# A decoder trunk on eight cores: 1/sqrt from ScalarE, another order of reads around the chunk splits, keys ahead of queries, and squares added up on GpSimd

### Which function is being tuned?

```python
u = rms_norm(h, norm_mix[0])
a = u @ w_in + b_in;  a = a[..., :d] * sigmoid(a[..., d:])       # 1024 -> 2048 -> 1024
c = depthwise_conv_31_taps(a);  c = silu(layer_norm(c, ln_g, ln_b))
h = h + c @ w_out + b_out
h = h + (silu(n @ w_gate) * (n @ w_up)) @ w_down                 # n = rms_norm(h, norm_ffn[0]), 2816 wide
k, v = split(rms_norm(h, kv_norm) @ w_kv);  k = rms_norm(k per head)
q = rms_norm(rms_norm(h, norm_mix[1]) @ w_q per head)
h = h + softmax_with_sink(q k^T / 8, window 128 + 16 meta) v @ w_o
h = h + (silu(n @ w_gate) * (n @ w_up)) @ w_down                 # n = rms_norm(h, norm_ffn[1])
```

### What was edited?

**1/sqrt.** ACT's function is `Abs_reciprocal_sqrt` in place of `Sqrt`; DVE's reciprocal goes, at all seven norms. The refinement by three DVE instructions stays.

**Convolution's output.** ACT makes the high halves too, one tile behind its SiLU; DVE makes the low halves (POOL did), and splits chunk C_CO + 1 in two parts, one ahead of the norm and one behind the eight tiles.

**Squares.** Three buffers. POOL adds the squares of tiles 0 to 5 of each norm into `sq_sum`; PE sums `sq_sum`, tile 6 and tile 7, so three sums a norm. For the first norm all three stand ahead of the last tile of the first gate-and-up chunk; for the second, `sq_sum` and tile 6 stand behind the last output tile of w_down.

**A turn of gate and up.** Both `low_half` copies are read first, ahead of `hi(c)`; on DVE `lo(c)` stands last.

**Keys and values.** The keys' norm goes ahead of the queries' copy; the first four scores go ahead of the queries' norm, the last six parts of the values behind all scores; `v_sb` is scaled behind the first half of the probabilities.

```diff
+SQS, SQ_ADDED = 3, 6
...
             def h_square(n):
                 act.wait_ge(h_done, n + 1)
-                if n >= 2:
-                    act.wait_ge(h_sum, n - 1)
-                act.activation(sq[:, n % 2, :], h[:, n % KT, :], ACT.Square).then_inc(hsq_done, 1)
+                if n >= SQS:
+                    act.wait_ge(*sq_read(n - SQS))
+                act.activation(sq[:, n % SQS, :], h[:, n % KT, :], ACT.Square).then_inc(hsq_done, 1)
...
-                act.activation(dst, sums, ACT.Sqrt, bias=eps).then_inc(root_ready, 1)
+                act.activation(inverse_of(sums), sums, ACT.Abs_reciprocal_sqrt, bias=eps).then_inc(root_ready, 1)
...
+            def conv_high(k):
+                act.wait_ge(u_done, k + 1)
+                act.activation(conv_hl[:, k, 0, :], ubuf[:, k % 4, :], ACT.Copy).then_inc(ahi_done, 1)
...
             for f in range(FT):
                 low_half(O_GU0 + 2 * f)
-                if f == 0:
-                    low_half(O_GU0 + 1)
+                low_half(O_GU0 + 2 * f + 1)
                 hi(C_GU0 + f + AHEAD)
...
                 if f >= 1:
-                    low_half(O_GU0 + 2 * f + 1)
                     hid_high(f - 1)
...
+            def add_squares(norm):
+                for m in range(1, SQ_ADDED):
+                    pool.wait_ge(hsq_done, norm * KT + m + 1)
+                    if m == 1 and norm:
+                        pool.wait_ge(h_sum, 1)
+                    if m >= 2:
+                        pool.wait_ge(sq_added, norm * (SQ_ADDED - 1) + m - 1)
+                    pool.tensor_tensor(sq_sum[:, :], sq[:, (norm * KT) % SQS, :] if m == 1 else sq_sum[:, :],
+                                       sq[:, (norm * KT + m) % SQS, :], ALU.add).then_inc(sq_added, 1)
...
             for f in range(FT):
                 if f >= 1:
                     gate_sum(f)
+                    up_sum(f)
                 dve.wait_ge(gs_sum, f + 1)
                 dve.tensor_tensor(gs[:, :], gs[:, :], rb[:, 0:T2], ALU.mult).then_inc(gs_done, 1)
-                lo(C_GU0 + f + AHEAD)
+                dve.wait_ge(us_sum, f + 1)
+                dve.tensor_tensor(hm[:, f % 3, :], hm[:, f % 3, :], rb[:, 0:T2], ALU.mult).then_inc(us_done, 1)
                 if f >= 1:
                     hid_product(f - 1)
-                    up_sum(f)
...
+                lo(C_GU0 + f + AHEAD)
...
-                if j >= 1:
-                    sum_square(2 * j - 2)
-                    sum_square(2 * j - 1)
...
-                if k == FT - 1 and m >= 1:
+                if k == FT - 1 and m == KT - 1:
+                    sum_added(1)
                     sum_square(KT + m - 1)
...
-            values_product(range(0, 2))
+            values_product(range(0, 1))
             turn_stage(S_Q)
-            values_product(range(2, 4))
+            values_product(range(1, 2))
+            pe.wait_ge(q_copied, 1)
+            pe.wait_ge(kt_done, 1)
+            for u in range(PER):
+                scores(u)
             q_norm_sums()
-            pe.wait_ge(kt_done, 1)
-            for u in range(UNITS):
+            for u in range(PER, UNITS):
                 scores(u)
-                if u == UNITS // 2 - 1:
-                    values_product(range(4, 6))
-            values_product(range(6, KT)).then_inc(products, 1)
+            values_product(range(2, KT)).then_inc(products, 1)
```

More of the change, by code:

```diff
@@ L309, in like, with inverse_of @@
             return buf[:, 0:ap.shape[1]]
+        def inverse_of(sums):
+            n = sums.shape[1]
+            return inv_buf[:, 2 * T2:2 * T2 + n] if n == UNITS else inv_buf[:, 0:n]
         def col(name, i):
@@ L315, in gcol, with sq_read @@
             return gain[:, PARS[name] + i:PARS[name] + i + 1]
+        def sq_read(n):
+            norm, m = n // KT, n % KT
+            if m < SQ_ADDED:
+                return sq_added, norm * (SQ_ADDED - 1) + max(m, 1)
+            return h_sum, norm * (KT - SQ_ADDED + 1) + 2 + m - SQ_ADDED
         def tapw(ct, w):
@@ L505, in _ @@
                     splits += 1
-            load_table(ACT.Sqrt)
+            load_table(ACT.Abs_reciprocal_sqrt)
             for half in range(2):
@@ L519, in _ @@
                                bias=col("ln_b", k)).then_inc(u_done, 1)
-            load_table(ACT.Sqrt)
+                if k >= 1:
+                    conv_high(k - 1)
+            conv_high(KT - 1)
+            load_table(ACT.Abs_reciprocal_sqrt)
             hi(C_CO + AHEAD)
@@ L689, in lo, with lo_part @@
                                   ALU.subtract).then_inc(lo_done, 1)
+            def lo_part(c, half):
+                at = half * CH // 2
+                dve.wait_ge(hi_done, c - C_CO + 1)
+                return dve.tensor_tensor(w_lo[:, slot(c), at:at + CH // 2], chunk(c)[:, at:at + CH // 2],
+                                         w_hi[:, slot(c), at:at + CH // 2].bitcast(F32), ALU.subtract)
             def rms(i, dst, sums, n):
+                t, inv = like(nt_buf, dst), inverse_of(sums)
                 dve.wait_ge(root_ready, i + 1)
-                dve.reciprocal(like(inv_buf, dst), dst).then_inc(newton, 1)
-                refine(i, dst, sums, n)
-            def refine(i, dst, sums, n):
-                t, inv = like(nt_buf, dst), like(inv_buf, dst)
-                dve.wait_ge(newton, 4 * i + 1)
                 dve.scalar_tensor_tensor(out=t, in0=sums, scalar=n * EPS, in1=inv, op0=ALU.add, op1=ALU.mult)\
                    .then_inc(newton, 1)
-                dve.wait_ge(newton, 4 * i + 2)
+                dve.wait_ge(newton, 3 * i + 1)
                 dve.scalar_tensor_tensor(out=t, in0=t, scalar=-0.5, in1=inv, op0=ALU.mult, op1=ALU.mult)\
                    .then_inc(newton, 1)
-                dve.wait_ge(newton, 4 * i + 3)
+                dve.wait_ge(newton, 3 * i + 2)
                 dve.scalar_tensor_tensor(out=dst, in0=t, scalar=1.5, in1=inv, op0=ALU.add, op1=ALU.mult)\
                    .then_inc(newton, 1)
-                dve.wait_ge(newton, 4 * i + 4)
+                dve.wait_ge(newton, 3 * i + 3)
             def act_low(n):
@@ L853, in _, with conv_low @@
                .then_inc(csq_added, 1)
-            lo(C_CO + 1)
+            lo_part(C_CO + 1, 0)
             rms(R_LN, rb[:, 0:T2], ps[:, 6, 0:T2], D)
             dve.wait_ge(cc_done, 2)
-            def ln_high(k):
-                dve.wait_ge(u_done, k + 1)
-                dve.tensor_copy(conv_hl[:, k, 0, :], ubuf[:, k % 4, :]).then_inc(ahi_done, 1)
+            def conv_low(k):
+                dve.wait_ge(ahi_done, k + 1)
+                dve.tensor_tensor(conv_hl[:, k, 1, :], ubuf[:, k % 4, :], conv_hl[:, k, 0, :].bitcast(F32),
+                                  ALU.subtract).then_inc(alo_done, 1)
             for k in range(KT):
                 dve.tensor_tensor(conv[:, k, 0:T2], conv[:, k, 0:T2], rb[:, 0:T2], ALU.mult).then_inc(ln_mul, 1)
-                if k >= 2:
-                    ln_high(k - 2)
-            ln_high(KT - 2)
-            ln_high(KT - 1)
+                if k >= 3:
+                    conv_low(k - 3)
+            for k in range(KT - 3, KT):
+                conv_low(k)
+            lo_part(C_CO + 1, 1).then_inc(lo_done, 1)
             lo(C_CO + 2)
@@ L1010, in _ @@
             exp_biases(1)
+            probabilities(0)
             dve.wait_ge(products, CHUNK_END[C_V])
@@ L1016, in _ @@
                    .then_inc(v_done, 1)
-            probabilities(0)
             probabilities(1)
@@ L1112, in pair_product @@
                         if n == 2 * KT - 2:
+                            if KT - 2 in sums:
+                                sum_added(0)
                             for m in sums:
```

54 lines of the change are left out of this document (24 added, 30 removed).

### What did one profiled run look like?

The page is one execution under the profiler, slowest core; times in us unless marked ns, Lnnn a source line. Parts: engine busy times, 40 slices in busy tenths (PEclk is TensorE's granted clock), DMA queues, the critical chain, the costliest instruction groups (busy, mean ns, idle before and its releaser), DMA issues.

```text
span 423.6 us, 5985 instructions; the slowest of 8 cores (413.7 to 423.6 us)
## 1 busy us (share of the span) xinstructions
PE 401.8 (95%) x2230; PEld 337.9 (80%) x2230; DVE 271.2 (64%) x524; ACT 192.5 (45%) x357; POOL 82.2 (19%) x127
## 2 busy tenths in 40 slices
PE   5799999999699999999999999999999798999996
PEld 5699999999599999999999998899985672433432
DVE  2689999999846787777777776576644642112301
ACT  3147889925524755555555555536311360100000
POOL 2048788930800001111111111000000000000000
PEclk9588888888768888899999999999999699999999
DMA  7998434305132555555655665765699999999990
GB/s 210 325 340 302 156 101 169 129 2 198 58 142 101 198 198 200 198 200 198 206 201 207 218 218 181 252 214 193 220 299 339 335 338 348 340 352 348 338 318 25
DMA packets 13565, 94.41 MB, mean 223 GB/s; under 512 B 1504, under 2 KB 1888, under 8 KB 2272
## 3 DMA queue, kind: packets, MB, share of 16 engines
q1 hardware_dynamic: 13248, 93.73, 64.5%
q10 hardware_dynamic: 288, 0.30, 0.3%
HBM read 93.77 MB, written 0.26 MB: 222 GB/s over the span
## 4 chain that ended last, share of the span: by engine, by line
PE 55%; issue 13%; ACT 12%; DVE 12%; POOL 5%; DMA 2%; DVEq 0%; ACTq 0%; POOLq 0%
PE ps L1215 16%; PE ps L1100 16%; PE ps L1101 7%; ACT w_hi L431 7%; PE ps L1132 6%; PE ps L1121 2%; POOL acc_p L664 2%; ACT prod L497 2%; PE ps L1099 2%; DMA par<-parameters 2%; POOL conv_hl L640 1%; DVE hm L890 1%; DVE w_lo L688 1%; ACT diag L501 1%; PE ps L1098 1%
## 5 line engine op out<-in xcount | busy, mean ns | idle before, releaser
L688 DVE TENSOR_TENSOR w_lo<-raw,w_hi 128x2048 fp32r<-128x2048 f32 x39 | 89.7, 2302 | 39.0 <-ACT w_hi L431 39.0
L1100 PE MATMUL ps<-act_hl,w_hi 128*128 128x416 f32 x322 | 104.8, 382 | 0.0
L1101 PE MATMUL ps<-act_hl,w_lo 128*128 128x208 f32 x322 | 85.4, 265 | 0.0
L431 ACT ACTIVATE w_hi<-raw 128x2048 fp32r<-128x2048 f32 x39 | 74.1, 1903 | 0.7 <-PE ps L1101 0.7
L1101 PEld LDWEIGHTS ps<-act_hl,w_lo 128*128 128x128 f32 x322 | 65.1, 202 | 0.1
L1100 PEld LDWEIGHTS ps<-act_hl,w_hi 128*128 128x128 f32 x322 | 64.0, 199 | 1.1 <-issue 0.9
L1132 PE MATMUL ps<-u,raw 128*128 128x238 f32 x256 | 63.7, 423 | 0.0
L1132 PEld LDWEIGHTS ps<-u,raw 128*128 128x128 f32 x256 | 57.9, 226 | 5.9
L1100 PE MATMUL ps<-hid,w_hi 128*128 128x416 f32 x168 | 51.9, 372 | 0.0
L811 DVE SCALAR_TENSOR_TENSOR ps<-apad,par,ps 128x238 f32<-128x238 f32 x112 | 43.8, 457 | 0.0
L1101 PE MATMUL ps<-hid,w_lo 128*128 128x208 f32 x168 | 43.6, 259 | 0.0
(11 more groups left out here) (169 smaller groups left out, 582.8 us busy)
## 6 DMA issues: line engine op xcount, KB each, us to landing
raw<-w_ffn_gu SPq DMA_DIRECT2D x30, 1024.0 KB, 5.0
raw<-w_ffn_down SPq DMA_DIRECT2D x15, 1024.0 KB, 4.9
raw_w<-w_ffn_gu SPq DMA_DIRECT2D x10, 1024.0 KB, 16.1
raw<-w_conv_in SPq DMA_DIRECT2D x8, 1024.0 KB, 19.7
raw_w<-w_ffn_down SPq DMA_DIRECT2D x5, 1024.0 KB, 24.6
raw<-w_conv_out SPq DMA_DIRECT2D x4, 1024.0 KB, 6.9
raw<-w_queries SPq DMA_DIRECT2D x4, 1024.0 KB, 5.6
raw<-w_attn_out SPq DMA_DIRECT2D x4, 1024.0 KB, 6.0
```

Source lines behind the costliest of these rows:

```text
L431: act.activation(w_hi[:, slot(c), :], chunk(c), ACT.Copy).then_inc(hi_done, 1)
L688: dve.tensor_tensor(w_lo[:, slot(c), :], chunk(c), w_hi[:, slot(c), :].bitcast(F32), ALU.subtract).then_inc(lo_done, 1)
L1100: pe.matmul(*whole, start=first, stop=False)
L1101: return pe.matmul(*small, start=False, stop=False)
```

### How fast was the old version?

| | us |
|---|---|
| median of 3 runs | 430.71 (428.45 to 447.89) |
| the profiled execution | 425.41 |
| its span on the slowest core (core 4) | 423.6 |
| spans of the eight cores | 413.7 to 423.6 |
| PE busy | 401.8 (95%) |
| DVE, ACT, POOL busy | 271.2, 192.5, 82.2 |
| moved by DMA | 94.41 MB, mean 223 GB/s |

### What happened to the run time?

Run time went down by 3.7%.

The changed kernel takes **412.61 us** (median of 4 runs, 411.66 to 416.24) where the kernel before took 429.63 (428.45 to 447.89) beside it: ratio 0.963, 95% interval 0.955 to 0.971, a gain of 17.0 us. Its profiled execution took 411.85 us against 425.41. That is 13.6 us, where the sum had 14.7. The other 3.4 us are distance between median and profiled execution: 4.2 us before, 0.8 after. One thing has to be said to read all that follows: the granted clock of TensorE differs between cores, executions and chips whatever the kernel, so stretches are compared between cores with the same clock, and ratios and differences on the first chip leave out executions in which one die was slowed.

A forecast was written before the change was run, and what follows sets the result against it. Bounds in turn: PE to 305 us, softmax path to 341, then PE with the stream 5 us ahead. Compute terms 7.8 + 4.1 + 4.8 = 16.7, stream limit 14.7; the smaller, off median 430.71, gave 416.0, range 411 to 421.

The forecast's parts named there:

- stream limit: Whole kernel: weight stream ends 9.7 us earlier and has 5.0 us of lead to lose, so the gain is 14.7 us.
- LN to w_out: Layer norm to w_out: first chunk without PE's waits gains 5.5 us, second chunk 1.9 us.
- What is late next: End of w_out: DVE and ACT rounds of 6.50 us against 5.55 us chunks make tile 6 of h late, 0.5 us back.
- Times 0.868: Slow stretch up to w_out: 9.0 us saved shrinks to 7.8, as work moves from the slow clock to behind it.
- Squares, 2.1 and 1.9 + 1.2: Five fewer sums on PE save 2.1 us in w_out and 1.9 in w_down; a vanished wait there saves 1.2.
- Gate and up, 1.0: End of the gate-and-up turns: PE's wait for the last hidden tile goes, 1.0 us with the restart.
- Keys to softmax, 4.8: Keys to first turned tile: no reciprocal or keys' square wait, scores earlier, first turned tile at 336.0 for 340.74, 4.8 us.
- Compute ends last: Rival, end of kernel: stream starts earlier or runs faster, so compute's 16.7 us counts, 414.0 or 412.8 us; chance 0.18.
- The handover costs more: Rival, w_out: ACT and DVE take 0.9 us a tile, not 0.75, PE waits 2 to 4 us; 418 to 420, chance 0.15.
- The inverse root is dear: Rival, norms: inverse root costs as much as root and reciprocal, 1.45 and 2.9 us back; 418.4 us, chance 0.04.
- The slow clock lasts: Rival, past 185 us: PE stands less, so the 0.81 clock goes on; up to the keys, 433 us; chance 0.05.
- DVE and POOL take turns: Rival, w_out, gate and up, keys: DVE waits up to 0.69 us a turn for POOL, 2.8 back, 418.8 us; chance 0.08.

The follow-up runs named there:

- run 3: Changed kernel with only the first half of each of the last five weight chunks loaded, third chip: 406.79 us, ratio 0.956.
- run 1: Changed kernel again, unedited, on the first chip: 405.35 us, ratio 0.968 to the kernel before.
- run 2: Changed kernel again, unedited, on the third chip: 412.46 us, beside 424.74 for the kernel before.
- run 7: Changed kernel with VectorE making each low half of a weight in w_out one round later: 411.95 us on the second chip, 411.81 on the third.
- run 5: Changed kernel with eight sums of squares a norm on TensorE again, no POOL additions and two square buffers, first chip: 403.51 us, ratio 0.962.
- run 8: Kernel before with only the new order of the gate-and-up turns: 423.25 us; changed kernel with the old order: 413.23 us, ratio 0.974.
- run 9: Changed kernel with the old order around the scores (keys' norm behind the queries again), second chip: 411.45 us, ratio 0.972.
- run 10: Changed kernel with square root on ScalarE and reciprocal on VectorE again in all norms, second chip: 413.96 us, ratio 0.976.
- run 6: Changed kernel with both halves of each w_out round's weight split put ahead of the round's tiles of h, first chip: 413.42 us.

### Why the prediction came out as it did

The predicted 416.0 and its range 411 to 421 were sized by the stream limit, 14.7 us off. The mechanism held: the stream is the bound at the end (run 3), and the gain is 12.8 us in the median of cores of either clock. The median came 3.4 below the forecast because the sum was taken from a median that lay 5.3 us above its profile. Part of the agreement is luck. The measured gain of 17.0 us holds more than the change: beside the kernel before on one chip it was 13.1 us in run 1 (405.4 from 418.4) and 12.3 in run 2. The first profiled execution ended where it did by a low clock and not by the stream. And at the full clock two misses nearly cancel, the turns of gate and up at 1.0 for 6.6 us and the late tile of h at 0.5 for 4.6; any surplus of compute is then swallowed by the stream limit. By step:

- **LN to w_out** (5.5 + 1.9, and 2.1 of squares, 9.5): right, 9.5 us at 0.81 and 8.9 at the full clock.
- **What is late next** (0.5 back): mis-sized for the full clock. I took the chunk at 5.55 us there. At 0.81 nothing is lost; at 4.82 the same 6.5 us rounds cost 2.7 us of waiting and some 2 us of half clock (run 7: 4.6 us together). Two signs failed on core 4: no idle over 0.3 us in w_out (0.61), and a wait of at most 1 us in the first gate-and-up chunk (2.71, with the clock at 0.50 behind it). In w_out itself the clock stayed up, as forecast.
- **Times 0.868**: right in kind. At 0.81 gate and up is 0.5 us longer although its new order takes 0.8 off, 1.3 us for the 1.2 of the prediction, because more of it falls under the slow stretch, which ends near 184 us in every kernel (183.5 to 185.0 before, 182.6 to 184.1 in run 2) although the program is 10 us further on.
- **Squares, 2.1 and 1.9 + 1.2**: w_down measured 3.1 (run 5), right. The 2.1 in w_out are not kept at the full clock: PE meets the late tile sooner by as much, and run 5 is not slower for it.
- **Gate and up, 1.0**: the step that failed most. "PE never stood in the turns" was read from core 4, which at 0.81 was slower than the ring of 5.06 us and afterwards lived on its lead. Core 0 of the same profile had its chunks 5.06 us apart from the fourth on, and core 4 itself came to 5.06 for its last three. The order is worth 0.8 + 0.9 us at 0.81 and 6.6 + 0.9 at the full clock (run 8).
- **Keys to softmax, 4.8**: 6.1 us on core 5, 5.2 on core 0. I gave the order too much and the inverse root too little (run 9: 0.65 to the first turned tile; run 10: 3.3). The scores started 5.8 us sooner, as forecast. The reciprocal at the layer norm, put at nothing, is worth 0.7 us of w_out at the full clock (run 10: 21.1 for 20.4).
- **Compute sum 16.7**: 18.8 to 19.7 on the two pairs of run 2. **Stream 14.7**: 13.2 on them, 12.8 in the median. Its start 9.7 us earlier was right at 0.81 (10.2); the lead was not all there to lose, since PE takes up the last chunk 1.1 us behind its landing, and the transfer took 1.7 us longer. PE waits in the last five chunks, 5 us, where I put 2 in three.
- **The rivals.** *Compute ends last* is what the first profile shows, but through 0.81 in the second feed-forward, not through an early stream. *The handover costs more*: no, DVE and ACT kept 0.72 us a tile. *The inverse root is dear*: no, 0.43. *The slow clock lasts*: it did not; it came late in the first profile on all cores, on a stretch with slack, and in run 6 on two, where it cost some 6 us. *DVE and POOL take turns*: half true, and free:

Run 2, core 5, DVE and POOL in one turn:

```profile
209.06 2.29 DVE L715 TENSOR_TENSOR w_lo<-raw,w_hi 128x2048 fp32r<-128x2048 f32 x1 [0.58 <-ACT w_hi L447]
...
209.64 2.21 POOL L703 TENSOR_TENSOR hid<-hm,hid 128x208 fp32r<-128x208 f32 x1 [2.60 <-ACT hid L565]
```

POOL's subtraction, 0.64 us alone, starts 0.6 us behind DVE's split and lasts 2.21, until 0.5 us behind its end. All 38 whole splits take 2.28 to 2.29. By the rule of the Trainium skill ("SBUF — State Buffer", section "Who interferes with whom") the later of the two waits; the trace agrees, and in the turns of the new order the later one is POOL, which has time. I had let DVE lose.

### What carries over to other kernels?

Before costing a loop over two engines, compare its period with the bound engine's at every clock that a core of the profile shows: a ring of 5.06 us was hidden at 5.55 us a chunk and set the pace at 4.82. When an earlier stage gets faster, write down what each later stage was waiting behind; here five sums fewer led PE into a wait of the same size. And when a stream is saturated to the end, only work ahead of the event that releases it counts in full, and what comes behind it only as far as the stream has a lead: 18.8 us of compute gave 13.2.

### What did the runs show of the hardware that I had not expected?

- **0.81 is neither a matter of the die nor of load alone.** On cores 2 to 7 (kernel before, third chip), on 4 to 7, on 2, 3, 6 and 7, or on 6 and 7 alone (second chip) the clock stood at 0.81 and returned to 1.00 near 184 us, PE at 100% busy across it; the other cores of the same die were not touched. The Trainium skill, "TensorE: Matmul & The Clock Gate", section "Seeing it yourself", tells of a peak-current limit that takes a whole die to 13/16 (0.81) and holds it while the load lasts; the level agrees, the extent and the end do not, and the measurement decides here.
- **The same wait, two outcomes.** In run 10 cores 1 and 2 stand alike (0.95 and then 2.19 us). Windows of core 1, then of core 2:

```profile
300.00:304.00 4.00, 1.81 (x12) 0.95 (x9) 3.59 (x6) 0.00 (x0) 0.00 (x0) 1.00 0.97 315
306.00:308.00 2.00, 2.00 (x11) 1.51 (x9) 1.35 (x8) 0.00 (x0) 0.00 (x0) 0.50 1.01 307
...
300.00:304.00 4.00, 1.81 (x11) 0.90 (x8) 3.64 (x6) 0.00 (x0) 0.00 (x0) 1.00 0.96 309
306.00:308.00 2.00, 2.00 (x20) 1.96 (x20) 1.25 (x9) 0.50 (x3) 0.00 (x0) 1.00 0.99 344
```

  Core 1 falls to 0.50 and needs 13.95 us to the first turned tile, core 2 stays at 1.00 and needs 9.28. A wait's price is then its length, or that and 4.7 us more, and one profile does not tell which.
- **One kernel, measured three times**: 412.6, 405.4 and 412.5 us. The kernel is the same each time, and on cores of equal clock most stretches agree to 0.1 us, w_down and the way from the keys to the first turned tile among them; gate and up does not (109.9 to 113.1 at the full clock), so a difference of 1 us there needs more than one core.
